# Hybrid mixer and mixture-of-experts layer: twenty of the input projection's weight chunks computed by seven block products of half width

## The diff under test

Chunks 4 to 23 (tiles 8 to 47) are computed as a 2 x 2 block product: the 2048 rows in two halves, the chunk's 256 columns in two halves, and the tokens split into even and odd ones. Seven products of 8 matmuls each, of half the token width, stand in for two tiles of 16 matmuls. GpSimd builds four weight sums for each chunk (one over a block of the chunk itself), with room for one set of sums beside the chunk. The four sums of token blocks are built once by DVE, in the place of `hT` (the residual), which is written to DRAM first and read back after chunk 23. ACT moves the first product to SBUF; DVE adds the six others in seven additions, put between its other work. The seven products go through four PSUM banks by turns. The input projection's other chunks keep their full products, over the tokens in the new order.

```diff
+        uE = [[uT[:, 8 * k:8 * (k + 1), r * HT:(r + 1) * HT] for r in range(2)] for k in range(2)]
+        uS = big[:, RING + KD * T:RING + 2 * KD * T].rearrange("p (s k j) -> p s k j", s=4, j=HT)
...
+            sp.wait_ge(s["x_ev"], 9)
+            sp.dma_start(h_rows, big[:, RING + KD * T:RING + 2 * KD * T]).then_inc(X_IN[0], 16)
             for c in range(2, (NIN + NOUT) // 2):
...
                 sp.wait_ge(s["in_tile"], 2 * c - 2)
+                if c == FOLD[-1] + 2:
+                    sp.dma_start(big[:, RING + KD * T:RING + 2 * KD * T], h_rows).then_inc(X_IN[1], 16)
...
+            def weight_sums(c):
+                n = FOLD.index(c)
+                s1, s2, s4 = sums_at(c)
+                (b11, b12), (b21, b22) = weight_blocks(c)
+                if c == 13:
+                    pool.wait_ge(s["ho_ps"], HGH)
+                if n:
+                    pool.wait_ge(s["fold_ps"], 5 * n)
+                pool.wait_ge((s["in_a"], s["in_b"])[c % 2], 16 * (c // 2 + 1))
+                V.tensor_tensor(s1, b12, b11, ALU.subtract).then_inc(s["fold_ready"], 1)
+                pool.wait_ge(s["fold_ready"], 4 * n + 1)
+                V.tensor_tensor(s2, b22, s1, ALU.subtract).then_inc(s["fold_ready"], 1)
+                V.tensor_tensor(b12, b22, b12, ALU.subtract).then_inc(s["fold_ready"], 1)
+                if n:
+                    pool.wait_ge(s["in_tile"], 2 * FOLD[n - 1] + 2)
+                pool.wait_ge(s["fold_ready"], 4 * n + 2)
+                V.tensor_tensor(s4, b21, s2, ALU.subtract).then_inc(s["fold_ready"], 1)
...
             for p in range(SSH // 2):
+                if p == 3:
+                    for c in FOLD:
+                        if c <= 15:
+                            weight_sums(c)
+                if p in (5, 7) and (p + 27) // 2 in FOLD:
+                    weight_sums((p + 27) // 2)
...
+            def first_product(c):
+                n = FOLD.index(c)
+                b = tile_blocks(c)
+                act.wait_ge(s["fold_ps"], 5 * n + 1)
+                V.activation(b[0][1], pb[START[c]][:, 0:HT - FROM[TILES[2 * c]] // 2], ACT.Copy).then_inc(s["x_ev"], 1)
...
+            def adds_a(c):
...
+                dve.wait_ge(s["x_ev"], 10 + n)
+                dve.wait_ge(s["fold_ps"], 5 * n + 2)
+                add(lo0, lo1, 1).then_inc(s["fold_added"], 1)
+                dve.wait_ge(s["fold_ps"], 5 * n + 3)
+                add(lo1, lo1, 2).then_inc(s["fold_added"], 1)
+                dve.wait_ge(s["fold_ps"], 5 * n + 4)
+                dve.wait_ge(s["fold_added"], 4 * n + 2)
+                add(hi0, lo1, 3).then_inc(s["fold_added"], 1)
+
+            def adds_b(c):
...
+                dve.wait_ge(s["fold_ps"], 5 * n + 5)
+                dve.wait_ge(s["fold_added"], 4 * n + 3)
+                add(hi1, hi0, 4)
+                add(lo1, lo1, 4).then_inc(s["fold_added"], 1)
+                dve.wait_ge(s["in_tile"], 2 * c + 1)
+                dve.wait_ge(s["in_ev"], 4 + 2 * c)
+                dve.wait_ge(s["fold_added"], 4 * n + 4)
+                add(lo1, lo1, 5).then_inc(s["in_ev"], 1)
+                dve.wait_ge(s["in_tile"], 2 * c + 2)
+                add(hi0, hi0, 6).then_inc(s["in_ev"], 1)
...
             level_diff(0)
             level_diff(1)
+            for c in (4, 5):
+                adds_a(c)
+                adds_b(c)
             level_scale(0)
+            adds_a(6)
             level_store(-1)
             for l in range(NLEV):
                 if l + 2 < NLEV:
                     level_diff(l + 2)
                 if l + 1 < NLEV:
                     level_scale(l + 1)
+                (adds_a if l % 2 else adds_b)((l + 12 + l % 2) // 2)
                 level_store(l)
                 conv_sum(l)
...
+            def folded_tiles(c, second):
...
+                def block(i, w, y):
+                    return product(pb[(START[c] + i) % 4][:, 0:HT - f], [(w[:, k, :], y[:, k, f:HT]) for k in range(8)])
+
+                if not second:
...
+                        pe.wait_ge(s["fold_added"], 4 * n - 1)
...
+                    block(0, b11, uE[0][0]).then_inc(s["fold_ps"], 1)
+                    if c - 1 in FOLD:
+                        pe.wait_ge(s["fold_added"], 4 * n)
+                    block(1, b21, uE[1][0]).then_inc(s["fold_ps"], 1)
+                    pe.wait_ge(s["in_ev"], 4 + 2 * c - 1)
+                    pe.wait_ge(s["sums_in"], NA + 4)
+                    pe.wait_ge(s["fold_ready"], 4 * n + 2)
+                    block(2, s2, uS[:, 1, :, :]).then_inc(s["fold_ps"], 1)
+                    pe.wait_ge(s["in_ev"], 4 + 2 * c)
+                    pe.wait_ge(s["fold_ready"], 4 * n + 3)
+                    block(3, t3, uS[:, 2, :, :]).then_inc(s["fold_ps"], 1)
+                else:
+                    pe.wait_ge(s["x_ev"], 10 + n)
+                    block(4, s1, uS[:, 0, :, :]).then_inc(s["fold_ps"], 1)
+                    pe.wait_ge(s["fold_added"], 4 * n + 1)
+                    block(5, b22, uS[:, 3, :, :]).then_inc(s["in_tile"], 1)
+                    pe.wait_ge(s["fold_added"], 4 * n + 2)
+                    pe.wait_ge(s["fold_ready"], 4 * n + 4)
+                    block(6, s4, uE[1][1]).then_inc(s["in_tile"], 1)
```

More of the change, by code:

```diff
@@ L227, in hymba_moe_layer @@
         wT = part(13376, NA * P)
+        FOLD = (4, 5, 6, 7, 8, 9, 10, 11, 12, 13, 14, 15, 16, 17, 18, 19, 20, 21, 22, 23)
+        NF = len(FOLD)
+        HT = T // 2
+        START, cur = [], 0
+        for c in range(NIN // 2):
+            START.append(cur)
+            cur = (cur + (3 if c in FOLD else 2)) % 4
+        OUT0 = cur
+        uE = [[uT[:, 8 * k:8 * (k + 1), r * HT:(r + 1) * HT] for r in range(2)] for k in range(2)]
+        uS = big[:, RING + KD * T:RING + 2 * KD * T].rearrange("p (s k j) -> p s k j", s=4, j=HT)
         FC = NIN // 2 + 1
@@ L236, in hymba_moe_layer, with blocks3, sums_at, tile_blocks @@
         wT1, wT2, wT4 = (part(lo, 8 * P).rearrange("p (k c) -> p k c", c=P) for lo in (10880, 11904, 2176))
+        def blocks3(*places):
+            return [v.rearrange("p (k c) -> p k c", c=P) for v in places]
+        sums_early = blocks3(*(xv[:, a, :] for a in range(3)))
+        sums_late = blocks3(Wb[:, 0:1024], Wb[:, 1024:2048], hv[:, 0:2, :].rearrange("p a c -> p (a c)"))
+        def sums_at(c):
+            return sums_late if 13 <= c < 24 else sums_early
+        def tile_blocks(c):
+            t0 = TILES[2 * c]
+            v = proj[:, t0:t0 + 2, :].rearrange("p a (j r) -> p r a j", r=2)
+            return [[v[:, r, a, FROM[t0] // 2:HT] for a in range(2)] for r in range(2)]
         fout = big[:, E_AT[0]:E_AT[0] + NA * D].rearrange("p (a d) -> p a d", a=NA)
@@ L598, in spread_rows, with weight_blocks @@
                                       rows_d[r0:r0 + n, :].rearrange("r t -> (r t)").partition_broadcast(P))
-            for p in range(SSH // 2):
+            def weight_blocks(c):
+                w = wchunk(c % 2)
+                return [[w[:, 8 * k:8 * (k + 1), j * P:(j + 1) * P] for j in range(2)] for k in range(2)]
+            def weight_sums(c):
[15 more added lines that the diff above has]
+                V.tensor_tensor(s4, b21, s2, ALU.subtract).then_inc(s["fold_ready"], 1)
+            for p in range(SSH // 2):
+                if p == 3:
[4 more added lines that the diff above has]
+                    weight_sums((p + 27) // 2)
                 if p >= 3:
@@ L607, in _ @@
             spread_rows(floor_rows, SSH + MLH, MLH).then_inc(s["floor_rows_in"], 16)
+            for c in FOLD:
+                if 17 < c:
+                    weight_sums(c)
             pool.wait_ge(s["sq_ready"], 3)
             V.tensor_tensor(sq8[:, 0:4, NM:T], sq8[:, 0:4, NM:T], sq8[:, 4:8, NM:T], ALU.add).then_inc(s["pairs_added"], 1)
-            def weight_blocks(c):
-                w = wchunk(c % 2)
-                return [[w[:, 8 * k:8 * (k + 1), j * P:(j + 1) * P] for j in range(2)] for k in range(2)]
             def fold1(c):
                 if c > FC:
-                    pool.wait_ge(s["fold_ps"], 5 * (c - 1 - FC) + 3)
+                    pool.wait_ge(s["fold_ps"], 5 * (NF + c - 1 - FC) + 3)
                 pool.wait_ge((s["in_a"], s["in_b"])[c % 2], 16 * (c // 2 + 1))
@@ L722, in _ @@
             act.wait_ge(s["gate_part"], 1)
-            V.activation(gpart, pb[5][:, 0:T], ACT.Copy).then_inc(s["gate_sb"], 1)
+            V.activation(gpart.rearrange("p (j r) -> p r j", r=2),
+                         pb[5][:, 0:T].rearrange("p (r j) -> p r j", r=2), ACT.Copy).then_inc(s["gate_sb"], 1)
             act.wait_ge(s["lb_diff"], 1)
@@ L730, in tile_out, with tile_step @@
             def tile_out(u, func=ACT.Copy):
+                f, bank = FROM[TILES[u]], pb[(START[u // 2] + u % 2) % 4]
                 act.wait_ge(s["in_tile"], u + 1)
-                V.activation(proj[:, TILES[u], FROM[TILES[u]]:T], pb[u % 4][:, FROM[TILES[u]]:T], func).then_inc(s["in_ev"], 1)
+                if u % 2 == 0 and u // 2 - 1 in FOLD:
```

(150 more changed lines are left out.)

32 lines of the change are left out of this document (17 added, 15 removed).

## The computation

```python
h = jnp.concatenate([meta, x], axis=1)                      # 272 x 2048
u = rmsnorm(h, norm_mix_w[layer])
proj = (u @ w_in[layer]).astype(jnp.float32)                # 2048 x 6680
(hq, hf, hi, hg, mq, mk, mv, mo, mi, mf, sz, sxbc, sdt) = split_last(proj, IN_SPLITS)
y_a = hgrn2_mixer(hq, hf, hi, hg, ...)                      # 4 heads, "levels" in the kernel
y_b = mlstm_mixer(mq, mk, mv, mo, mi, mf, ...)              # 4 heads, "gate" in the kernel
y_c = mamba2_mixer(sz, sxbc, sdt, ...)                      # 16 heads, "SSM pairs"
h = h + jnp.concatenate([y_a, y_b, y_c], axis=-1) @ w_out[layer]
h = h + hierarchical_moe(rmsnorm(h, norm_ffn_w[layer]), ...)   # 32 experts, 12 MB of weights each
return rmsnorm(h, final_norm_w)[:, N_META:]
```

## Baseline

| | before |
|---|---|
| median (lowest to highest) of 3 runs, us | 1498.44 (1498.37 to 1498.96) |
| the profiled execution's own time, us | 1498.66 |
| its span, us | 1496.9 |
| PE busy, share of span | 86% |
| DVE, ACT, POOL busy | 31%, 19%, 6% |
| mean granted TensorE clock | 0.923 |
| HBM read, written | 481.17 MB, 2.39 MB |
| chain of waits: PE, DMA | 56%, 42% |

### Profiler output for the unedited kernel

How to read it: one execution, slowest core, us unless ns; L and a number is a source line. 1 busy time by engine, 2 the same in 40 slices (tenths; PEclk the granted TensorE clock), 3 DMA queues, 4 the chain that set the end, 5 groups by cost and what they waited for, 6 DMA issues and landing times.

```text
span 1496.9 us, 18991 instructions
## 1 busy us (share of the span) xinstructions
PE 1286.3 (86%) x8026; PEld 752.3 (50%) x8026; DVE 463.6 (31%) x1099; ACT 282.8 (19%) x433; POOL 83.5 (6%) x104
## 2 busy tenths in 40 slices
PE   9999999999999999887677678868877876787796
PEld 7888888778889996322232223223222322232242
DVE  3414542341214213443223223222322321322234
ACT  3212413112132123211111111111111111000003
POOL 3100000000003740000000000000000000000000
PEclk9999999999999999988898988888888899788799
DMA  8452354443446758999999999999999999999997
GB/s 236 152 169 91 97 132 139 143 135 114 134 146 226 282 165 340 433 434 432 431 429 430 433 433 430 432 432 431 433 433 432 430 432 430 431 426 433 433 429 320
DMA packets 106758, 484.35 MB, mean 324 GB/s; under 512 B 19980, under 2 KB 91944, under 8 KB 93256
## 3 DMA queue, kind: packets, MB, share of 16 engines
q1 hardware_dynamic: 104320, 478.65, 79.3%
q0 software_dynamic: 1104, 3.49, 0.7%
q10 hardware_dynamic: 1272, 1.28, 0.2%
HBM read 481.17 MB, written 2.39 MB: 323 GB/s over the span
## 4 chain that ended last, share of the span: by engine, by line
PE 56%; DMA 42%; DVE 1%; issue 1%; ACT 0%; SPq 0%; POOL 0%; DVEq 0%; POOLq 0%
DMA big<-in_moe_w_dram 41%; PE bank L1562 25%; PE bank L1956 8%; PE bank L1878 5%; PE bank L1985 4%; PE bank L1998 3%; PE bank L1632 2%; PE bank L1932 2%; PE bank L1969 2%; PE bank L1669 1%; PE bank L1645 1%; PE bank L1711 1%; DMA big<-in_x_dram 1%; DMA out_dram<-big 0%; PE bank L1918 0%
## 5 line engine op out<-in xcount | busy, mean ns | idle before, releaser
L1956 PE MATMUL bank<-big 128*32 128x512 f32 x2016 | 292.1, 733 | 187.0 <-DMA big<-in_moe_w_dram 185.7
L1562 PE MATMUL bank<-big 128*128 128x272 f32 (+2 forms) x1664 | 379.7, 388 | 0.6 <-DVE colc L1077 0.5
L1562 PEld LDWEIGHTS bank<-big 128*128 128x128 f32 x1664 | 313.3, 190 | 54.3 <-DVE colc L1077 0.6
L1956 PEld LDWEIGHTS bank<-big 128*32 128x32 f32 x2016 | 74.0, 131 | 400.9 <-issue 204.9
L1401 DVE COPY big<-bank 128x512 f32<-128x512 f32 x32 | 22.1, 692 | 509.3 <-PE bank L1956 507.5
L1414 DVE TENSOR_TENSOR big<-big,bank 128x512 f32<-128x512 f32 x240 | 146.1, 679 | 14.3 <-PE bank L1998 14.3
L1985 PE MATMUL bank<-big 128*32 128x512 f32 x992 | 132.8, 683 | 0.5 <-DVE big L1406 0.5
L1998 PE MATMUL bank<-big 32*128 32x512 f32 x480 | 127.1, 633 | 1.1 <-ACT big L944 0.7
L931 ACT ACTIVATE big<-bank 128x512 f32<-128x512 f32 x32 | 19.1, 597 | 370.0 <-PE bank L1932 370.0
L1985 PEld LDWEIGHTS bank<-big 128*32 128x32 f32 x992 | 32.5, 122 | 95.3 <-issue 94.3
L1998 PEld LDWEIGHTS bank<-big 32*128 32x128 f32 x480 | 46.8, 183 | 62.1 <-DVE big L1414 41.6
(11 more groups left out here) (335 smaller groups left out, 940.9 us busy)
## 6 DMA issues: line engine op xcount, KB each, us to landing
big<-in_moe_w_dram SPq DMA_DIRECT2D x92, 4096.0 KB, 32.7
big<-in_w_in_dram SPq DMA_DIRECT2D x25, 2048.0 KB, 8.3
big<-in_w_out_dram SPq DMA_DIRECT2D x7, 2048.0 KB, 8.4
big<-in_moe_w_dram SPq DMA_DIRECT2D x6, 2048.0 KB, 20.7
big<-in_moe_w_dram SPq DMA_DIRECT2D x4, 1024.0 KB, 20.3
big<-gate_rows POOLq DMA_DIRECT2D x8, 272.0 KB, 3.4
big<-in_x_dram SPq DMA_DIRECT2D x2, 1024.0 KB, 6.3
big<-in_w_in_dram SPq DMA_DIRECT2D x2, 1024.0 KB, 11.5
```

Source lines behind the costliest of these rows:

```text
L1562: last = V.matmul(outs, a, b, start=start and j == 0, stop=stop and j == n - 1)
L1956: last = V.matmul(pb[2 + r][CAP * g:CAP * (g + 1), :], xsT[:, k % 4, k // 4, :], w[:, k, :], start=j == 0, stop=j == 3)
```

## A guess before measuring

TensorE was taken to bound the input projection. About 29 us saved by the folded chunks minus 10 us of stalls in the HGRN levels gave 19 us net, so 1479 us, range 1469 to 1490.

## On the chip

The edit cost 1.7% of the run time.

The kernel takes 1523.8 us (1521.91 to 1527.85, 4 runs) against 1498.4 us before: a ratio of 1.0171, 95% interval 1.016 to 1.0183. It is slower by 25 us, where 19 us less had been forecast.

A forecast was written before the change was run, and what follows sets the result against it.

The forecast's parts named there:

- TensorE sets the pace: Input projection: TensorE busy 100.00 of 100 us, so less TensorE time starts the experts' stage earlier by as much.
- The twenty chunks save 28 to 30 us: Folded chunks of the input projection: seven half-width products save 28 us of TensorE time in all, perhaps 30.
- The additions stand behind a difference and a scaling in the levels: HGRN levels: TensorE stalls about 1.5 us after each of seven levels, roughly 10 us.
- GpSimd's sums take 9.4 us a chunk and arrive in time: Folded chunks: 4 x 2.35 = 9.4 us of sums, less than TensorE's 13 us, so they should arrive in time.
- VectorE can afford the additions: Folded chunks: seven DVE additions at 0.29 us are 2 us a chunk, affordable in sum.
- Little stall in the SSM part: SSM and gate parts: additions stand where the products have just ended, so little stall was expected.
- The residual's store hides: Saving and rereading 2.2 MB of residual hides where the DMA queues are under half busy.
- The strongest other way: Folded chunks: twenty waits of 2 us or more for sums or banks, plus level stalls, about 1510 us; slower: 0.07.

## Review

### Why the prediction was wrong

The main cause of the 25 us: while one of GpSimd's weight sums runs, 2.4 us at a time, VectorE's operations on SBUF beside it stand still. With the sums cut to 16 columns, TensorE's work unchanged, the output projection started at 442.13 us instead of 484.87 us: the sums cost 42.7 us of the stage, more than the seven products save. The convolution's multiply-adds went from 500 to 1200 ns on average, 2.5 us each when beside a sum; the additions that free PSUM banks stood behind such operations in VectorE's queue; and TensorE, which had waited there for nothing longer than 0.9 us, stopped for up to 5.0 us at a time and then ran at low clock.

For operations with two SBUF inputs it is GpSimd's reads that hold them: with GpSimd kept as busy by fills that read nothing, multiply-adds took 501 ns and the output projection started at 450.15 us, 34.7 us earlier. Scalings with one SBUF input are held by fills too. Two of TensorE's stalls stand behind scalings; they and the low clock after them are 10.9 us of the 34.7 (7.9 and 3.0), and as a fill is shorter than a sum (0.96 us, not 2.4), it stays open whether reads or the length of GpSimd's operation make these.

The Trainium skill states the rule for two inputs in "SBUF — State Buffer", section "Who interferes with whom": a VectorE instruction with two SBUF inputs contends with a GpSimd instruction that reads SBUF, and whoever is second blocks until the first has ended. The runs agree: three multiply-adds took 7.50 us beside sums and 1.57 us with GpSimd idle, and 501 ns each beside fills. The same section says that scalings can enter a mode in which they contend with GpSimd too; beside fills, which read nothing, they took 644 ns for 410.

The account of the stage. Tile 6 is in the last chunk ahead of the folded ones, so what lies before it is no work of the folding:

| what | start of tile 6, us | start of the output projection, us | between, us |
|---|---|---|---|
| before | 61.05 | 458.80 | 397.8 |
| seven products for twenty chunks, sums cut to 16 columns, additions ahead of the level's difference and scaling | 64.04 | 431.45 | 367.4 (-30.3) |
| the same, additions behind them | 65.97 | 442.13 | 376.2 (+8.8) |
| the same, fills for the sums: GpSimd occupied and late, without reads | 67.45 | 450.15 | 382.7 (+6.5) |
| GpSimd's true sums: the changed kernel | 66.27 | 484.87 | 418.6 (+35.9) |

With the 5.2 us that the changed kernel loses ahead of tile 6 these steps add up to 26.1 us.

Point by point:
- TensorE sets the pace, so its time there is the kernel's. Right, both ways: what the stage loses, 26.1 us, is what the kernel loses, since the rest takes 1038 us in both.
- The twenty chunks save 28 to 30 us. Right. With the other costs away the folded part is 30.3 us shorter. A chunk 136 tokens wide takes 5.76 + 7.61 = 13.4 us in the chain of that run, where 13.3 were put; the tiles of 272 tokens took mostly 7.53 us and not the 7.39 of the row used, which is why it is the upper end.
- The additions stand behind a difference and a scaling in the levels, 10 us of stalls. Right: 8.8 us, of which 6.9 are waits (seven, of 0.7 to 1.2 us).
- GpSimd's sums take 9.4 us a chunk and arrive in time. Nearly: one set came late. The sums of chunk 18 stand in GpSimd's queue behind the last spreading of gate rows, which waits for VectorE; TensorE waited 5.6 us for them, and with fills in their place lateness cost 6.5 us, clock included.
- VectorE can afford the additions, 2 us a chunk, and GpSimd's 9.4 us a chunk of sums cost nothing but their own time. This step failed: it put the effect of GpSimd's sums on VectorE at nothing, without a reason, and they cost 42.7 us of the stage. VectorE's durations were read where GpSimd was idle (GpSimd busy 0.00 of 100 us from 100 to 200 us) and carried over to a stage where it would be busy for 42.5 of 100 us. The additions themselves kept their price (288 ns; one input is PSUM); the old operations around them changed theirs.
- Little stall in the SSM part. Wrong by the same step: beside sums the six scalings of a pair took 7.6 to 9.4 us in place of 1.3 us, and TensorE stood idle twice, for 4.3 and 3.6 us, until the addition behind them came. Which property of the sums holds scalings is open, as said above.
- The residual's store hides. Wrong by 5 us: put ahead of the small parameter loads it held them up, tile 2 started 3.5 us later than before (34.09 us for 30.55), and at low clock its matmuls took 9.22 us for 7.53. With the store issued after the next weight load tile 2 started at 31.01 us and tile 6 at 61.51 us, not 66.27.
- Not in the sum at all: the clock. In the changed kernel TensorE was granted 0.50 to 0.63 just after each wait of 3.1 us and more. Six times 48 matmuls, 5.83 us at full clock, took 7.22, 7.50, 8.55, 7.50, 7.50 and 7.21 us, 10.5 us more in all; tile 2 took 1.7 us more, and 32 matmuls behind the late sums took 6.51 us where they took 3.81 with the sums cut to 16 columns. Together that is 14.9 us of the changed kernel's stage.
- The strongest other way, sums and VectorE's queue chaining into each other, named the right two engines and put 1510 us; it had the chain as waits for sums or banks at 2 us a chunk, not as held operations, and a chance of 0.07 was too little for a stage that set GpSimd to work beside a busy VectorE for the first time.

Without the cost of the full sums the stage would end at 442.13 us. With the 1038.7 us that follow, and the 1.7 us by which a time exceeds its span, the kernel would take about 1482.5 us (an estimate from the two runs), 3.5 us above the forecast; the late start, 4.9 us in that run, is more than that. What was missed is above all one interaction, not the arithmetic of the change. No complete kernel that was run is faster than the one before: the best, with the additions ahead of the level's operations, took 1512.45 us.

### What to carry to other kernels

A duration from a profile holds for the neighbours that it was measured with. Before giving an idle GpSimd long elementwise work, list which operations of VectorE will run beside it and have two SBUF inputs: each short one can cost a whole GpSimd operation, here 2.5 us for 0.5 (scalings with one input were held here too), and in a queue that frees TensorE's banks that is paid by TensorE, and again in its clock. Put what releases the critical engine ahead of such operations, and large stores behind small loads that something waits for.

### What the runs showed of the hardware

- Beside a sum of 128x1024 on GpSimd, VectorE's 128x271 multiply-add took 2.5 us for 0.50; the sums themselves, 2.35 us in the kernel before, took 2.37 to 2.52 us on average. Beside fills of 128x1024, 0.96 us each, it took 501 ns.
- Additions with one input in PSUM were untouched by the sums: 288 ns, as in the kernel before.
- A scaling by a column (one SBUF input, 128x144) took 283 ns with GpSimd nearly idle, 683 ns on average with the sums and 714 ns with fills. Six scalings in a row took 1.3 us with GpSimd idle, 3.0 to 3.6 us beside fills and 7.6 to 9.4 us beside sums.
- With the sums cut to 16 columns TensorE's waits for additions were 1.2 us at most, and from 100 to 400 us it was granted 1.00. In the changed kernel, after waits of 3.1 to 5.6 us, it was granted 0.50 to 0.63 at first. A wait of 2.7 us ahead of tile 2 was followed by a granted clock of 0.50 in one run (additions moved ahead) and of 1.00 in another (the same with the sums cut to 16 columns); in the first of these a later wait of 2.3 us was followed by 0.61 over 2.7 us, and 48 matmuls took 7.50 us.
